# Merge stage of a hybrid trunk layer: row sums kept in DRAM after the first quarter, another product order, gate sums one round earlier

## The chip, the cores and the metric

One core of a Trainium2 chip runs the whole layer as one program. The metric is the device time of one execution in microseconds (us), lower is better. The engines are named as in the profile: PE (TensorE), PEld (its weight loads), DVE (VectorE), ACT (ScalarE), POOL (GpSimd) and SP (SyncE), whose queue issues nearly all DMAs of the stage.

## What is computed

The layer normalises and modulates the tokens, mixes them, and sends them through a mixture of experts. The change touches one step of the mixer, the merge of its two branches:

```
gates = sigmoid(proj[..., 3*D_HYENA + 4*D_RET:])
g_hy, g_ret = split(gates, 2)
merged = g_hy * (y_hy @ w_hy_o) + g_ret * (y_ret @ w_ret_o)
```

`proj` is `h @ w_in`, so the two gates are a product of the normalised tokens `h` (2176 tokens, 1024 channels) with 2048 columns of `w_in`. The product with `w_out` and the experts follow.

## The kernel before, in words

`phase_merge` makes `merged` in 16 rounds. Tokens are halved into two lots of 1088, and a round takes 272 tokens of each. The output channels are cut into 4 quarters of 256, and a quarter takes 4 rounds (`r // 4` is the quarter `c`, `r % 4` the block `b`). The gate product of a round is a 2 by 2 block product (halves of channels by halves of tokens), done with seven products in place of eight, as Winograd's form of Strassen's scheme: sums of weight blocks S1 to S4, sums of row blocks t1 to t4, and sums of results (U3, c11, c12, c22 in the code). The row blocks are `b11, b21, b12, b22` (tiles `hT6_*`, 544 KB each), and `t1 = b12 - b11`, `t2 = b22 - t1`, `t3 = b22 - b12`, `t4 = b21 - t2`; t3 is written over b12 and t4 over b21.

A round is a row of 11 chunks on PE. Chunks 0 to 6 are the seven products in the order of the list `PRODUCTS`, chunks 7 to 10 the four branch projections (y0 to y3 here). Every chunk is 24 matmuls of 272 columns: two output banks p = 0, 1, four steps of the inner dimension, three matmuls each, because every fp32 operand is split into a high and a low part. ACT makes the high part of the rows of a chunk (`split_rows`, L2129), DVE the low part (L2212), three chunks ahead of PE, in a ring of four slots: the slot of chunk n is filled again for chunk n + 4. The weights of a quarter are split in the same way in the last round of the quarter before (`split_gates`, L2136 and L2217; projections L2141 and L2223).

Results leave the banks in three ways: ACT copies a product that is still needed (`copied`, L2153), DVE adds a copy to a bank (c11 L2229, c12 L2235, c22 L2239), and DVE multiplies a projection by its gate (`merged`, L2248, L2253, L2255). The banks are shared: products 0, 2, 4 and 6 go to one pair (`out_a`), 3 and 5 to another (`out_d`), so PE waits for the copy or sum that empties a bank. POOL makes the four row sums of each round (L2312 to L2321), two differences of results per round (L2342) and, in block b = 2, the four sums of the next quarter's weights (L2327 to L2333). Each engine executes its own instruction list in order and waits on semaphores; the order is written out by hand in the loops `for n in range(CHUNKS)`. SP's list is in order too: a wait in it holds back every later DMA.

Of the kernel before, what the change touches and what calls it, by code (L numbers as in the profile page):

```python
# [9 lines left out]
ALU = mybir.AluOpType  # L10
# [1889 lines left out]
def phase_merge(nc, d, s):  # L1900
# [9 lines left out]
    PRODUCTS = [(A11, "b11"), (A12, "b21"), (S2, "t2"), (S4, "b22"), (S3, "t3"), (S1, "t1"), (A22, "t4")]  # L1910
    with ExitStack() as ctx:
# [17 lines left out]
        V, P1, P3, U3, D = range(5)  # L1929
# [13 lines left out]
        hld = {n: sem(f"ld_hT_{n}") for n in ("b11", "b21", "b12", "b22")}  # L1943
# [6 lines left out]
        SUMS = {S1: 1, S2: 2, S4: 3, S3: 4}  # L1950
# [3 lines left out]
        GD = counted("pool_sums", ["d0", "d1"])  # L1954
        AC = counted("act_sums", [f"{n}{p}" for n in ("p1", "v", "p3", "u3") for p in range(2)])
        AG = counted("act_gates", [f"g{n}{p}" for n in range(3) for p in range(2)])
        VC = counted("dve_sums6", ["c110", "c111", "c120", "c220", "c121", "c221"])
# [13 lines left out]
        with nc.Block() as block:  # L1971
            @block.sync
            def _(sp):
                had(sp, st)

                def load_h(r, name):
                    k, t = int(name[1]) - 1, int(name[2]) - 1
                    at = tokens(r)[t]
                    sp.dma_start(hT[name][:], d["hT"][:, HK * k:HK * k + HK, at:at + BW]).then_inc(hld[name], 16)

# [34 lines left out]
                for r in range(ROUNDS):  # L2015
# [22 lines left out]
                    if b == 1 and c + 1 < QUARTERS:  # L2038
# [13 lines left out]
            def _(pe):  # L2052
# [10 lines left out]
                for r in range(ROUNDS):  # L2063
                    c = r // NB
                    for j, (a, rows) in enumerate(PRODUCTS):
# [1442 lines left out]
```

## Time and profile before

| | |
|---|---|
| median of 3 runs | 3356.8 us (3356.57 to 3357.61) |
| profiled execution | 3348.86 us, span 3347.1 us |
| PE busy | 3115.5 us, 93% of the span |
| DVE, ACT, POOL busy | 1917.5, 1442.3, 708.9 us |
| DMA | 601.81 MB, mean 180 GB/s |
| mean granted TensorE clock | 0.961 |
| merge stage on PE | first matmul at 1187.2 us, last at 1758.3 us |

Times inside the span are counted from its start. "Idle before" in a row of the timeline is the time in which the engine did nothing ahead of that instruction, and behind the arrow stands what ended it. Matmuls overlap in the pipeline, so the distance of two starts, not the duration of one, is what a matmul costs.

### The profile page before, as it was taken

How to read it: one execution, taken by the hardware profiler on the slowest of the kernel's cores; microseconds unless marked ns; L12 is line 12 of the kernel's file. 1: busy time of each engine (PE TensorE's matmuls, PEld its weight loads, DVE VectorE, ACT ScalarE, POOL GpSimd, SP SyncE). 2: the span in 40 equal slices, each digit the busy share in tenths (PEclk: the TensorE clock that was granted, in tenths of full speed). 3: DMA queues.
4: the chain of work that ended last, by engine and by line, in shares of the span. 5: the costliest groups of instructions: out<-in, count | busy, mean ns of one | idle time of the engine just before them, and what ended most of it. 6: DMA issues, size and time to landing. Idle time of an engine off the chain costs nothing. (4 is left out here: it accounts for less than half of the span.)

```text
span 3347.1 us, 55237 instructions
## 1 busy us (share of the span) xinstructions
PE 3115.5 (93%) x20775; PEld 2697.0 (81%) x20775; DVE 1917.5 (57%) x3101; ACT 1442.3 (43%) x2164; POOL 708.9 (21%) x514
## 2 busy tenths in 40 slices
PE   7899999899989769999997994999999999999995
PEld 2488888799845769999996773999999999899995
DVE  5523322433345579898975557665666555566556
ACT  4743343332234045555544541444444444444445
POOL 1011111000033236365430003122111111122122
PEclk9999999999989789999998995999999999999997
DMA  8733332422299855645536543565555555566666
GB/s 331 256 119 116 104 109 87 149 62 62 62 361 350 277 182 167 192 143 173 154 104 210 168 152 119 176 212 203 193 198 183 191 179 178 181 208 201 206 215 261
DMA packets 335464, 601.81 MB, mean 180 GB/s; under 512 B 27577, under 2 KB 215225, under 8 KB 331082
## 3 DMA queue, kind: packets, MB, share of 16 engines
q1 hardware_dynamic: 309279, 539.50, 47.7%
q0 software_dynamic: 16992, 54.88, 5.5%
q10 hardware_dynamic: 8976, 4.46, 0.4%
q8 instruction: 147, 2.41, 0.3%
q14 instruction: 70, 0.57, 0.0%
HBM read 470.10 MB, written 128.64 MB: 179 GB/s over the span
## 5 line engine op out<-in xcount | busy, mean ns | idle before, releaser
L71 PE MATMUL experts_bank<-experts_xT_high,experts_w_high_gu 128*128 128x272 f32 x2048 | 598.1, 292 | 7.2 <-DVE experts_w_low_gu L3246 5.5
L73 PE MATMUL experts_bank<-experts_xT_high,experts_w_low_gu 128*128 128x272 f32 x2048 | 591.7, 289 | 0.0
L72 PE MATMUL experts_bank<-experts_xT_low,experts_w_high_gu 128*128 128x272 f32 x2048 | 589.8, 288 | 0.0
L71 PEld LDWEIGHTS experts_bank<-experts_xT_high,experts_w_high_gu 128*128 128x128 f32 x2048 | 386.5, 189 | 18.7 <-issue 12.3
L72 PEld LDWEIGHTS experts_bank<-experts_xT_low,experts_w_high_gu 128*128 128x128 f32 x2048 | 387.5, 189 | 4.0
L73 PEld LDWEIGHTS experts_bank<-experts_xT_high,experts_w_low_gu 128*128 128x128 f32 x2048 | 386.3, 189 | 0.0
L3246 DVE TENSOR_TENSOR experts_w_low_gu<-experts_w_raw_gu,experts_w_high_gu 128x1024 fp32r<-128x1024 f32 x256 | 302.7, 1218 | 11.6 <-ACT experts_w_high_gu L3030 11.6
L2058 PE MATMUL merge_bank<-merge_rows_high,merge_w_gates_high 128*128 128x272 f32 x896 | 261.5, 292 | 29.8 <-DVE merge_rows_low L2212 23.4
L3030 ACT ACTIVATE experts_w_high_gu<-experts_w_raw_gu 128x1024 fp32r<-128x1024 f32 x256 | 257.0, 1045 | 13.3 <-DMA experts_w_raw_gu<-in_w_stream 13.3
L2060 PE MATMUL merge_bank<-merge_rows_high,merge_w_gates_low 128*128 128x272 f32 x896 | 260.3, 291 | 0.0
L2059 PE MATMUL merge_bank<-merge_rows_low,merge_w_gates_high 128*128 128x272 f32 x896 | 259.7, 290 | 0.0
L3385 POOL TENSOR_TENSOR experts_spare<-experts_spare 128x1 f32<-128x1 f32 x46 | 52.3, 1147 | 925.8 <-DVE experts_ye L3348 770.9
L71 PE MATMUL experts_bank<-experts_w_high_d,experts_hid_high 128*128 128x512 f32 x512 | 203.1, 397 | 5.4 <-DVE experts_hid_low L3324 5.4
L73 PE MATMUL experts_bank<-experts_w_high_d,experts_hid_low 128*128 128x512 f32 x512 | 203.9, 398 | 0.0
L72 PE MATMUL experts_bank<-experts_w_low_d,experts_hid_high 128*128 128x512 f32 x512 | 202.9, 396 | 0.0
L3318 DVE TENSOR_TENSOR experts_full<-experts_bank,experts_act_g 128x256 f32<-128x256 f32 x128 | 54.3, 424 | 251.0 <-issue 145.0
L2058 PEld LDWEIGHTS merge_bank<-merge_rows_high,merge_w_gates_high 128*128 128x128 f32 x896 | 170.2, 190 | 31.7 <-issue 31.7
L71 PE MATMUL hyin_pz<-hyin_hT_high,hyin_w_high 128*128 128x436 f32 (+1 forms) x480 | 176.1, 367 | 14.2 <-DVE hyin_hT_low L1381 14.2
L72 PE MATMUL hyin_pz<-hyin_hT_low,hyin_w_high 128*128 128x436 f32 (+1 forms) x480 | 172.9, 360 | 0.0
L73 PE MATMUL hyin_pz<-hyin_hT_high,hyin_w_low 128*128 128x436 f32 (+1 forms) x480 | 172.8, 360 | 0.0
L2059 PEld LDWEIGHTS merge_bank<-merge_rows_low,merge_w_gates_high 128*128 128x128 f32 x896 | 170.2, 190 | 0.0
L2060 PEld LDWEIGHTS merge_bank<-merge_rows_high,merge_w_gates_low 128*128 128x128 f32 x896 | 169.9, 190 | 0.0
(423 smaller groups left out, 7391.3 us busy)
## 6 DMA issues: line engine op xcount, KB each, us to landing
experts_w_raw_gu<-in_w_stream SPq DMA_DIRECT2D x256, 512.0 KB
experts_w_raw_d<-in_w_stream SPq DMA_DIRECT2D x128, 512.0 KB, 6.1
merge_hT_b<-scratch_hT SPq DMA_DIRECT2D x64, 544.0 KB, 5.1
filters_wm<-in_w_mod SPq DMA_DIRECT2D x12, 2048.0 KB, 11.3
merge_y<-scratch_yhy SPq DMA_DIRECT2D x32, 544.0 KB, 4.1
merge_y<-scratch_yret SPq DMA_DIRECT2D x32, 544.0 KB, 4.2
x_early<-in_xs SPq DMA_DIRECT2D x17, 512.0 KB, 5.3
scratch_hT<-tokens_hT SPq DMA_DIRECT2D x17, 512.0 KB, 4.2
```

The costliest lines, as they stand in the source:

```text
L71: pe.matmul(out, lhs[0], rhs[0], start=start, stop=False)
L72: pe.matmul(out, lhs[0], rhs[1], start=False, stop=False)
L73: return pe.matmul(out, lhs[1], rhs[0], start=False, stop=stop)
L2058: pe.matmul(out, high, rh[:, w, q, :], start=not onto and q == 0, stop=False, skip_group_check=onto)
L2059: pe.matmul(out, high, rl[:, w, q, :], start=False, stop=False, skip_group_check=onto)
L2060: mm = pe.matmul(out, low, rh[:, w, q, :], start=False, stop=q == HK - 1, skip_group_check=onto)
L3030: act.activation(wh[kind][:, n % RINGS[kind], :], raw[kind][:, r, :], ACT.Copy).then_inc(*AW.inc(name))
L3246: v.tensor_tensor(wl[kind][:, w, :], raw[kind][:, n % STAGES[kind], :], wh[kind][:, w, :].bitcast(F32), ALU.subtract).then_inc(*VW.inc(name))
L3318: v.tensor_tensor(full[:, f % 2, :], pu[:, 0:CAP], act_g[:, 0:CAP], ALU.mult).then_inc(*VG.inc(f"m{f}"))
L3385: g.tensor_tensor(spare[:, column:column + 1], spare[:, 0:1], spare[:, 0:1], ALU.add)\
```

## The change

The order of the products becomes b11, b21, t2, t1, t3, t4, b22: t1 (with S1) moves in front of t3, and b22 (with S4) goes last. With it U3 is needed right after chunk 4, c22 is a sum of a bank and U3 that is made after chunk 4 and empties the bank for chunk 6, and POOL's two differences (L2342) and ACT's copy of P3 go away. t4 has a tile of its own.

Row sums are made in the four rounds of quarter 0 only. SP stores them to a DRAM scratch (`row_sums`) and loads them back in rounds 4 to 15, where b12 is not loaded any more. In quarter 0 POOL makes t1 to t4 (t1 and t2 of round 0: DVE). The weight sums of the next quarter are loaded at the end of block 0 in place of block 1; POOL's list is now: two weight sums of quarter 0, the row sums of rounds 0 to 3, then the weight sums of quarters 1, 2 and 3.

```diff
-    PRODUCTS = [(A11, "b11"), (A12, "b21"), (S2, "t2"), (S4, "b22"), (S3, "t3"), (S1, "t1"), (A22, "t4")]
+    PRODUCTS = [(A11, "b11"), (A12, "b21"), (S2, "t2"), (S1, "t1"), (S3, "t3"), (A22, "t4"), (S4, "b22")]
+    USE = {rows: n for n, (a, rows) in enumerate(PRODUCTS)}
...
+                def load_sum(r, name):
+                    sp.wait_ge(tst[name], 16 * NB)
+                    sp.dma_start(hT[name][:], d["row_sums"][r % NB, SUMMED.index(name)]).then_inc(hld[name], 16)
...
                     if more:
-                        sp.wait_ge(VH.sem, VH.at(r, "c0"))
-                        sp.wait_ge(GT.sem, GT.at(r, "t1"))
+                        sp.wait_ge(VH.sem, VH.at(r, "c1"))
+                        if r < NB:
+                            sp.wait_ge(GT.sem, GT.at(r, "t4"))
                         load_h(r + 1, "b11")
-                        sp.wait_ge(GT.sem, GT.at(r, "t3"))
-                        sp.wait_ge(VH.sem, VH.at(r, "c4"))
+                        load_h(r + 1, "b21")
+                    if r < NB:
+                        for name in SUMMED:
+                            sp.dma_start(d["row_sums"][r, SUMMED.index(name)], hT[name][:]).then_inc(tst[name], 16)
+                    for name in SUMMED if more and r + 1 >= NB else ():
+                        sp.wait_ge(VH.sem, VH.at(r, f"c{USE[name]}"))
+                        load_sum(r + 1, name)
+                    if more:
+                        sp.wait_ge(VH.sem, VH.at(r, "c6"))
                         load_h(r + 1, "b22")
-                        load_h(r + 1, "b12")
-                        sp.wait_ge(VH.sem, VH.at(r, "c6"))
-                        load_h(r + 1, "b21")
+                        if r + 1 < NB:
+                            sp.wait_ge(tst["t3"], 16 * r + 16)
+                            load_h(r + 1, "b12")
...
-                    if b == 1 and c + 1 < QUARTERS:
+                    if b == 0 and c + 1 < QUARTERS:
...
                             elif j == 5:
-                                pe.wait_ge(AC.sem, AC.at(r, f"p3{p}"))
-                                out = out_d(p)
-                            else:
                                 pe.wait_ge(AC.sem, AC.at(r, f"u3{p}"))
                                 out = out_a(p)
+                            else:
+                                pe.wait_ge(VC.sem, VC.at(r, f"c22{p}"))
+                                out = out_d(p)
...
+                def c22(r, p):
+                    v.wait_ge(AC.sem, AC.at(r, f"u3{p}"))
+                    v.wait_ge(PS.sem, PS.at(r, f"s3{p}"))
+                    v.wait_ge(VM.sem, VM.at(r - 1, ("m1", "r1")[p]))
+                    v.tensor_tensor(gate[:, p, 3, :], out_d(p), copy[:, p, U3, :], ALU.add).then_inc(*VC.inc(f"c22{p}"))
...
-                summed(S4, A12, S2, ALU.subtract, ready=((w_sum, 2),))
-                summed(S3, A11, A21, ALU.subtract, ready=((w_sum, 3),))
+                v.wait_ge(hld["b11"], 16)
+                v.wait_ge(hld["b12"], 16)
+                v.tensor_tensor(hT["t1"][:], hT["b12"][:], hT["b11"][:], ALU.subtract).then_inc(*GT.inc("t1"))
+                v.wait_ge(hld["b22"], 16)
+                v.wait_ge(GT.sem, GT.at(0, "t1"))
+                v.tensor_tensor(hT["t2"][:], hT["b22"][:], hT["t1"][:], ALU.subtract).then_inc(*GT.inc("t2"))
...
                             elif n == 5:
+                                c22(r, p)
+                            elif n == 6:
                                 c12(r, p)
-                                c22(r, p)
...
+                gate_sums(0)
+                for r in range(NB):
+                    row_sums(r)
+                for c in range(1, QUARTERS):
+                    gate_sums(c)
```

Untouched stands ACT's list of round 0: at n = 4 it splits the rows of chunk 7, then the second projection's weights (`split_projections(0, 1)`), and only then come the copies of U3.

Three places show how instructions move. The first is DVE's list from the first round's weights on (`w_gates` are the raw weights, `hT6_*` the row blocks; the row sums lack in the old list, POOL made them). Before:

```order
L2262 TENSOR_TENSOR merge_w_gates<-merge_w_gates 128x1024 x4
L2217 TENSOR_TENSOR merge_w_gates_low<-merge_w_gates,merge_w_gates_high 128x1024
L2212 TENSOR_TENSOR merge_rows_low<-merge_hT6_t2,merge_rows_high 128x1088
L2217 TENSOR_TENSOR merge_w_gates_low<-merge_w_gates,merge_w_gates_high 128x1024
L2212 TENSOR_TENSOR merge_rows_low<-merge_hT6_b22,merge_rows_high 128x1088
```

With the change:

```order
L2273 TENSOR_TENSOR merge_w_gates<-merge_w_gates 128x1024 x2
L2283 TENSOR_TENSOR merge_hT6_t1<-merge_hT6_b12,merge_hT6_b11 128x1088
L2286 TENSOR_TENSOR merge_hT6_t2<-merge_hT6_b22,merge_hT6_t1 128x1088
L2226 TENSOR_TENSOR merge_w_gates_low<-merge_w_gates,merge_w_gates_high 128x1024
L2221 TENSOR_TENSOR merge_rows_low<-merge_hT6_t2,merge_rows_high 128x1088
L2226 TENSOR_TENSOR merge_w_gates_low<-merge_w_gates,merge_w_gates_high 128x1024
L2221 TENSOR_TENSOR merge_rows_low<-merge_hT6_t1,merge_rows_high 128x1088
```

DVE makes t1 and t2 in the place of two weight sums, which went to POOL.

The second place is ACT's list of round 0 from n = 3 on (`w_y` are the projections' weights, L2153 and now L2164 the copies out of the banks). Before:

```order
L2129 ACTIVATE merge_rows_high<-merge_hT6_b21 128x1088
L2153 ACTIVATE merge_sums<-merge_bank6 128x272 x2
L2129 ACTIVATE merge_rows_high<-merge_y6 128x1088
L2141 ACTIVATE merge_w_y_high<-merge_w_y 128x1024
L2153 ACTIVATE merge_sums<-merge_bank6 128x272 x2
```

With the change:

```order
L2145 ACTIVATE merge_rows_high<-merge_hT6_b22 128x1088
L2145 ACTIVATE merge_rows_high<-merge_y6 128x1088
L2157 ACTIVATE merge_w_y_high<-merge_w_y 128x1024
L2164 ACTIVATE merge_sums<-merge_bank6 128x272 x2
L2145 ACTIVATE merge_rows_high<-merge_y6 128x1088 x2
```

One pair of copies (P3) is gone; the other (U3) stays behind the projection's split, and what waits for it on PE is now chunk 5, not chunk 6.

The third place is POOL's list from the row sums of round 2 or 3 to the first weight sums (t1 of a round is the first row). Before:

```order
L2316 TENSOR_TENSOR merge_hT6_b12<-merge_hT6_b22,merge_hT6_b12 128x1088
L2327 TENSOR_TENSOR merge_w_gates<-merge_w_gates 128x1024
L2329 TENSOR_TENSOR merge_w_gates<-merge_w_gates 128x1024
L2331 TENSOR_TENSOR merge_w_gates<-merge_w_gates 128x1024
L2333 TENSOR_TENSOR merge_w_gates<-merge_w_gates 128x1024
L2321 TENSOR_TENSOR merge_hT6_b21<-merge_hT6_b21,merge_hT6_t2 128x1088
L2342 TENSOR_TENSOR merge_sums<-merge_sums 128x272 x2
```

With the change:

```order
L2329 TENSOR_TENSOR merge_hT6_t1<-merge_hT6_b12,merge_hT6_b11 128x1088
L2333 TENSOR_TENSOR merge_hT6_t2<-merge_hT6_b22,merge_hT6_t1 128x1088
L2336 TENSOR_TENSOR merge_hT6_b12<-merge_hT6_b22,merge_hT6_b12 128x1088
L2342 TENSOR_TENSOR merge_hT6_t4<-merge_hT6_b21,merge_hT6_t2 128x1088
L2349 TENSOR_TENSOR merge_w_gates<-merge_w_gates 128x1024
L2351 TENSOR_TENSOR merge_w_gates<-merge_w_gates 128x1024
L2353 TENSOR_TENSOR merge_w_gates<-merge_w_gates 128x1024
L2355 TENSOR_TENSOR merge_w_gates<-merge_w_gates 128x1024
```

The weight sums of quarter 1 stand behind the last row sums of quarter 0; behind them POOL's list holds only the weight sums of quarters 2 and 3.

## Rows read from the trace of the kernel before

**Rows 1.** Stretches: length, busy by engine (PE, PEld, DVE, ACT, POOL), clock, DMA.

```profile
1290.00:1323.00 33.00, 31.06 (x245) 30.68 (x244) 32.80 (x26) 18.52 (x27) 22.70 (x7) 1.00 0.40 119
1323.00:1357.00 34.00, 30.80 (x232) 30.32 (x232) 32.47 (x28) 19.45 (x26) 17.29 (x6) 0.95 0.45 132
1390.00:1423.00 33.00, 33.00 (x264) 33.00 (x263) 26.65 (x24) 17.04 (x25) 14.13 (x6) 1.00 0.81 231
```

**Rows 2.** Timeline of PE, merge stage: start, duration, idle before and its end.

```profile
1207.04 0.56 PE L2058 MATMUL merge_bank<-merge_rows_high,merge_w_gates_high 128*128 128x272 f32 x1 [12.14 <-DVE merge_rows_low L2212]
1221.62 0.36 PE L2058 MATMUL merge_bank<-merge_rows_high,merge_w_gates_high 128*128 128x272 f32 x1 [0.56 <-ACT merge_sums L2153]
...
1309.33 0.29 PE L2060 MATMUL merge_bank<-merge_rows_high,merge_w_gates_low 128*128 128x272 f32 x1
1310.64 0.36 PE L2058 MATMUL merge_bank<-merge_rows_high,merge_w_gates_high 128*128 128x272 f32 x1 [1.02 <-issue]
1314.82 0.36 PE L2058 MATMUL merge_bank<-merge_rows_high,merge_w_gates_high 128*128 128x272 f32 x1 [0.92 <-issue]
1335.67 0.36 PE L2058 MATMUL merge_bank<-merge_rows_high,merge_w_y_high 128*128 128x272 f32 x1 [2.45 <-issue]
1341.01 0.37 PE L2058 MATMUL merge_bank<-merge_rows_high,merge_w_y_high 128*128 128x272 f32 x1 [0.75 <-DVE merge_m L2248]
1451.22 0.36 PE L2058 MATMUL merge_bank<-merge_rows_high,merge_w_gates_high 128*128 128x272 f32 x1 [1.01 <-issue]
```

**Rows 3.** Timeline of POOL: its train around round 3, and two late rounds.

```profile
1286.64 2.53 POOL L2312 TENSOR_TENSOR merge_hT_t<-merge_hT_b 128x1088 f32<-128x1088 f32 x1
...
1309.36 3.58 POOL L2321 TENSOR_TENSOR merge_hT_b<-merge_hT_b,merge_hT_t 128x1088 f32<-128x1088 f32 x1
...
1706.13 2.28 POOL L2342 TENSOR_TENSOR merge_sums<-merge_sums 128x272 f32<-128x272 f32 x2 [13.98 <-ACT merge_sums L2153]
...
1739.42 2.28 POOL L2342 TENSOR_TENSOR merge_sums<-merge_sums 128x272 f32<-128x272 f32 x2 [13.98 <-ACT merge_sums L2153]
```

**Rows 4.** Timelines of DVE, POOL, ACT and SP in round 0.

```profile
1194.47 10.12 DVE L2262 TENSOR_TENSOR merge_w_gates<-merge_w_gates 128x1024 f32<-128x1024 f32 x4 [4.11 <-DMA merge_w_gates<-in_w_gates]
...
1205.65 1.28 DVE L2212 TENSOR_TENSOR merge_rows_low<-merge_hT_t,merge_rows_high 128x1088 fp32r<-128x1088 f32 x1
1214.56 1.22 DVE L2223 TENSOR_TENSOR merge_w_y_low<-merge_w_y,merge_w_y_high 128x1024 fp32r<-128x1024 f32 x1
...
1195.38 3.46 POOL L2316 TENSOR_TENSOR merge_hT_b<-merge_hT_b 128x1088 f32<-128x1088 f32 x1
1198.80 3.46 POOL L2321 TENSOR_TENSOR merge_hT_b<-merge_hT_b,merge_hT_t 128x1088 f32<-128x1088 f32 x1
...
1199.95 1.06 ACT L2136 ACTIVATE merge_w_gates_high<-merge_w_gates 128x1024 fp32r<-128x1024 f32 x1 [10.91 <-DVE merge_w_gates L2262]
1220.13 1.06 ACT L2141 ACTIVATE merge_w_y_high<-merge_w_y 128x1024 fp32r<-128x1024 f32 x1 [2.13 <-DMA merge_w_y<-in_w_ret_o]
...
1215.81 1.22 SPq L1996 DMA_DIRECT2D merge_w_y<-in_w_ret_o  x2
```

**Rows 5.** Timelines of ACT, DVE and PE around chunk 5 of the last round.

```profile
1740.46 0.40 ACT L2153 ACTIVATE merge_sums<-merge_bank 128x272 f32<-128x272 f32 x1 [1.11 <-PE merge_bank L2060]
...
1741.89 1.29 DVE L2212 TENSOR_TENSOR merge_rows_low<-merge_y,merge_rows_high 128x1088 fp32r<-128x1088 f32 x1 [1.73 <-ACT merge_rows_high L2129]
1743.10 0.43 DVE L2235 TENSOR_TENSOR merge_gate<-merge_bank,merge_sums 128x272 f32<-128x272 f32 x1
1743.29 0.29 PE L2058 MATMUL merge_bank<-merge_rows_high,merge_w_gates_high 128*128 128x272 f32 x1
```

**Rows 6.** DMA issues of the merge stage: count, KB each, median us to landing.

```profile
merge_hT_b<-scratch_hT SPq DMA_DIRECT2D x60, 544.0 KB, 4.9
merge_y<-scratch_yret SPq DMA_DIRECT2D x32, 544.0 KB, 4.2
merge_w_gates<-in_w_gates SPq DMA_DIRECT2D x26, 256.0 KB, 5.5
```

More of the change, by code:

```diff
@@ L1920, in phase_merge @@
         rl = sb("rows_low", [P, RING, HK, BW], F32R)
-        hT = {n: sb(f"hT6_{n}", [P, HK, BW]) for n in ("b11", "b21", "b12", "b22", "t1", "t2")}
-        hT["t3"], hT["t4"] = hT["b12"], hT["b21"]
-        copy = sb("sums", [P, 2, 5, BW])
+        hT = {n: sb(f"hT6_{n}", [P, HK, BW]) for n in ("b11", "b21", "b12", "b22", "t1", "t2", "t4")}
+        hT["t3"] = hT["b12"]
+        copy = sb("sums", [P, 2, 3, BW])
         gate = sb("gate", [P, 2, 4, BW])
@@ L1928, in phase_merge @@
         bank = pb("bank6", [P, 8, 512])
-        V, P1, P3, U3, D = range(5)
+        V, P1, U3 = range(3)
+        SUMMED = ["t1", "t2", "t3", "t4"]
         def out_a(p):
@@ L1942, in phase_merge @@
         wld = sem("ld_wy")
-        hld = {n: sem(f"ld_hT_{n}") for n in ("b11", "b21", "b12", "b22")}
+        hld = {n: sem(f"ld_hT_{n}") for n in ("b11", "b21", "b12", "b22", "t1", "t2", "t3", "t4")}
+        tst = {n: sem(f"st_{n}") for n in SUMMED}
         yld = [sem(f"ld_y{k}") for k in range(YRING)]
@@ L1953, in phase_merge @@
         GT = counted("pool_rows", ["t1", "t2", "t3", "t4"])
[L1954 to L1955 removed]
+        AC = counted("act_sums", [f"{n}{p}" for n in ("p1", "v", "u3") for p in range(2)])
         AG = counted("act_gates", [f"g{n}{p}" for n in range(3) for p in range(2)])
[L1957 removed]
+        VC = counted("dve_sums6", ["c110", "c111", "c220", "c221", "c120", "c121"])
         VM = counted("dve_merge", ["m0", "m1", "r0", "a0", "r1", "a1"])
@@ L2144, in copied @@
                 def copied(r, j, p):
-                    name, slot, src = {0: ("p1", P1, out_a), 2: ("v", V, out_a), 3: ("p3", P3, out_d), 4: ("u3", U3, out_a)}[j]
+                    name, slot, used = {0: ("p1", P1, "c11"), 2: ("v", V, "c12"), 4: ("u3", U3, "c22")}[j]
                     act.wait_ge(PS.sem, PS.at(r, f"s{j}{p}"))
-                    if name == "p1":
-                        act.wait_ge(VC.sem, VC.at(r - 1, f"c11{p}"))
-                    elif name == "v":
-                        act.wait_ge(VC.sem, VC.at(r - 1, f"c12{p}"))
-                    else:
-                        act.wait_ge(GD.sem, GD.at(r - 1, f"d{p}"))
-                    act.activation(copy[:, p, slot, :], src(p), ACT.Copy).then_inc(*AC.inc(f"{name}{p}"))
+                    act.wait_ge(VC.sem, VC.at(r - 1, f"{used}{p}"))
+                    act.activation(copy[:, p, slot, :], out_a(p), ACT.Copy).then_inc(*AC.inc(f"{name}{p}"))
                 def sigmoid(r, n, p):
@@ L2160, in sigmoid @@
                     elif n == 1:
-                        act.wait_ge(VC.sem, VC.at(r, f"c22{p}"))
-                        at = gate[:, p, 2:4, :]
-                        act.activation(at, at, ACT.Sigmoid).then_inc(*AG.inc(f"g1{p}"))
-                    else:
-                        act.wait_ge(PS.sem, PS.at(r, f"s6{p}"))
-                        act.wait_ge(VM.sem, VM.at(r - 1, ("m0", "r0")[p]))
-                        act.activation(gate[:, p, 1, :], out_a(p), ACT.Sigmoid).then_inc(*AG.inc(f"g2{p}"))
+                        act.wait_ge(PS.sem, PS.at(r, f"s5{p}"))
+                        act.wait_ge(VM.sem, VM.at(r - 1, ("m0", "r0")[p]))
+                        act.activation(gate[:, p, 1, :], out_a(p), ACT.Sigmoid).then_inc(*AG.inc(f"g1{p}"))
+                    else:
+                        act.wait_ge(VC.sem, VC.at(r, f"c12{p}"))
+                        at = gate[:, p, 2:4, :]
+                        act.activation(at, at, ACT.Sigmoid).then_inc(*AG.inc(f"g2{p}"))
                 for n in range(3):
@@ L2187, in _ @@
                                 sigmoid(r, 0, p)
-                        if n == 6:
+                        if n in (6, 7):
                             for p in range(2):
-                                sigmoid(r, 1, p)
-                            for p in range(2):
-                                sigmoid(r, 2, p)
+                                sigmoid(r, n - 5, p)
                         if b == NB - 1 and c + 1 < QUARTERS:
@@ L2301, in _ @@
             def _(g):
-                for steps in (GT, GD):
-                    steps.give(g)
+                GT.give(g)
                 def rows(name):
```

74 lines of the change are left out of this document (34 added, 40 removed).

## Prediction, made before the changed kernel ran

> **What bounds the kernel now.** I read the merge stage in three views. The stretches first: in a quiet stretch of 33 us PE is busy for all of it, 264 matmuls, while DVE is busy 26.65 us and POOL 14.13; in the two stretches around round 3 PE lacks 1.9 and 3.2 us, and the second has a granted clock of 0.95 [rows 1]. So the stage is PE's, but for holes. Two late rounds stand 33.29 us apart on POOL [rows 3], which is 264 matmuls at 0.126 us, so a quiet round has no hole to win. The timeline of PE then names the holes [rows 2]: 12.14 us ahead of chunk 2 of round 0, 0.56 ahead of its chunk 6, and four in round 3 (1.02, 0.92, 2.45, 0.75). Rounds 7 and 11 repeat them: the same hole of round 3 and of round 7 stands at 1310.64 and 1451.22, 140.58 us apart, and four rounds at 33.29 are 133.16, so one turn of a quarter loses 7.4 us in all, with the low clock behind the largest hole and 0.2 us of restart at each. Three turns: 22 us, 0.7% of the time. That is all there is to win here, beside the start.
>
> The holes at a turn come from DVE. Its subtraction of 1088 elements takes 1.28 us alone [rows 4] and mostly longer beside POOL. The start shows how: DVE's first weight sum is issued at 1194.47, POOL's t3 and t4 at 1195.38 and 1198.80 take 3.46 each, DVE's second sum is through at 1199.95, when ACT takes it, and four sums need 10.12 us [rows 4]. This fits one rule to the tenth: the two take turns, one instruction each, DVE about 1.15 (1.28 less the overlap with the next) and POOL about 2.4 us (its shortest row reads 2.53, rows 3). Before round 3 POOL works from 1286.64 to 1312.94 without a break, eight sums [rows 3], and DVE, which then also splits the next weights, falls behind.
>
> **Rounds 7 and 11.** With no row sums, POOL has nothing to do there. DVE has some 28 us of work in the 33, so the four holes go, but not all: see the new wait, which is longest here. ACT copies U3 0.19 us after PE has gone over to chunk 5 (1740.46 against a start of 1740.27, that is 1743.29 less 24 times 0.126), DVE's split of chunk 8 ends and its next addition starts at 1743.10, lasts 0.43, and chunk 6 is due at 1743.29 [rows 5]. In the old list that addition was c12, and nobody needed it soon. Now it is c22, and chunk 6 waits for it. From the end of a DVE subtraction to PE takes 0.1 us (1206.93 to 1207.04, rows 4 and 2). So chunk 6 starts at 1743.63: 0.34 late, 0.41 with the restart. In a turn ACT first splits a weight (1.06) and DVE too, between chunk 4 and the split of chunk 8, which adds 1.1: 1.5 us. Gain of rounds 7 and 11: 2 × (7.4 − 1.5) = **−11.8 us**.
>
> **The quiet rounds** (1, 2, 4 to 6, 8 to 10, 12 to 15: twelve) pay 0.41 each: **+4.9 us**. POOL's row sums of quarter 0 start only when b12 has landed, after that split in each round, so they don't add to it.
>
> **Round 0.** The weights that DVE waits for land as before (the same DMAs in the same order), at 1194.47. POOL is now idle until S2 is there, so S1, S2 and t1 run alone, to 1198.0. From there POOL has four sums (S3, S4, t3, t4), and they take turns with DVE: t2 ends at 1201.6, the split of S2's weights at 1205.15, the split of t2 at 1208.75. Chunk 2 starts at 1208.85 in place of 1207.04: 1.8 late. POOL's t4 holds DVE up once more, to 1211.15; the nine operations that follow took 8.85 us before (1206.93 to the end of the row at 1214.56), so the split of the first projection is through at 1220.0 in place of 1215.78 [rows 4]. SP waits for it to load the second projection, ACT waits for that load 4.3 us later (1215.81 to 1220.13), splits it, and only then copies U3. Before, PE got its copy at 1221.62, 5.84 us behind DVE's split, and it was chunk 6 that waited, 0.56 us [rows 2]. The low clock behind the 12.14 cost 1.7: from 1207.04 to the due start of chunk 6, 1220.90, went 13.86 us for 96 matmuls of 0.126. Now it is **chunk 5** that waits, due at 1208.85 + 72 × 0.126 + 1.7 = 1219.6, and the copy is there at 1225.85: a hole of 6.2 us, with as much low clock behind it. Chunk 7 then starts at 1225.85 + 48 × 0.126 + 1.7 = 1233.6, before at 1221.62 + 3.03 = 1224.65: **+8.9 us**. The bounds: 6.5 if POOL's t4 doesn't catch DVE. Further on, SP now issues four stores and waits for t3's store before it loads b12 and y3. In the slot of y3's load there are 0 to 3 us of delay for chunk 10; I take **+1.5**.
>
> **Round 3.** The weight sums of quarter 1 are loaded early, but stand behind the row sums of round 3 in POOL's list. These wait for b12, loaded after the split of chunk 6 of round 2 and 4.9 us under way [rows 6]. That puts the train of eight at 15.3 to 14 us ahead of round 3, at 3.29 each as before (26.3 for eight) its end 11 to 12.3 us into the round, against 9.5 before (1312.94 less the round's start, 1309.46 − 48 × 0.126 = 1303.41). DVE is later by the same 1.5 to 2.8, and the first two holes (1.9) grow by that; the third becomes one of about 2.2 ahead of chunk 6, since c22 has no slack while DVE catches up. With restarts and two spells of low clock: 8.4 to 10 in place of 7.4, **+1.5**.
>
> **Rounds 5 and 9.** Eight loads of weights now go out behind the split of chunk 10, an estimated 8.5 us ahead of the round; at 0.6 each on SP [rows 4] and 5.5 under way [rows 6] the last lands 2 to 3 us into it. Four POOL sums of 2.4 in turns with DVE last until 16 or so. DVE's split of chunk 8 is ready at 16.7. It waits between 0 and 2.4 us, and chunk 6 with it; I take 0.7 each, **+1.4**, as the train mostly just ends.
>
> The extra 48 loads and 16 stores of 544 KB (12 loads fewer) add some 50 GB/s to a queue that moves 231 in the fullest stretch [rows 1]; they are issued a round ahead, I count nothing. The end of the stage moves everything behind it by the sum.
>
> **Sum:** −11.8 + 4.9 + 8.9 + 1.5 + 1.5 + 1.4 = +6.4 us. On the profiled execution that is 3348.86 + 6.4 = 3355.3; that execution is 8 us below the median, and the same shift on the median 3356.8 gives **3363.2 us**. From bounds: 6.5, 0, 1, 0 give about −0.5 + 0 = 3356; 8.9, 3, 3 and 4.8 with two spells of low clock give +15, 3372. A measurement of this kernel tells 0.2% (6.7 us) from no change, so the forecast lies just inside, at the bound.
>
> **Rivals.**
> A, DVE keeps its turn (the other side). If a queue with the next instruction ready holds on to the memory path, DVE runs S1, S2, t1, t2 and both splits in one go: chunk 2 at 1201.8, the projection's split at 1210.6, chunk 5 at 1216.4, chunk 7 at 1224.1, 0.5 earlier than before. Then −0.5 and no 1.5: 6.4 − 9.4 − 1.5 = −4.5, 3352.3. It decides at one point, whether S3 gets in between t1 and t2. Against it stands the row of 10.12, where four ready sums of DVE did not go through in one go [rows 4]. The Trainium skill, "SBUF — State Buffer", section "Who interferes with whom", says that an operation of VectorE with two inputs in SBUF and one of GpSimd block each other fully, and that whichever issues first has the path for its whole instruction; that bears out the lock, which this trace shows in 3.46 for 2.4, but does not say who is next, and the row says: the other one. 14%.
> B, the wait for c22 is hidden: PE accepts the wait late enough that 0.34 us don't show. The holes of about 1 us show in full, so little speaks for it. −4.9, 3358.3. 12%.
> C, the DMA queue. In quarters 1 to 3 seven loads of row blocks in place of four stand ahead of y3, which is issued about 6.5 us before ACT needs it and takes 4.2 [rows 6]. From 6.5 us on each us more costs a us in up to twelve rounds; with the full collision in rounds 5 and 9 (+7 with the clock), 3371 to 3376, say 3373. The queue moved 231 GB/s without a hole [rows 1], against it. 18%.
> D, the early weight sums do take effect in round 3 as well (POOL's row sums through sooner): then round 3 loses 1.5 like the others, 3355.8. POOL's list speaks against it. 5%.
>
> **How the numbers follow.** My forecast has 51%. Half of it lies above the bound (0.25), the rest within (0.26). A gives 0.08 faster, with some other small gain beside it, and 0.06 same, B and D 0.16 same and 0.01 slower, C 0.17 slower and 0.01 same. Faster 0.08, same 0.49, slower 0.43. The range 3351 to 3375 holds the forecast with its bounds, B, D, most of A and most of C.
>
> **What would show it.** Round 0: a PE hole of about 6 us ahead of its chunk 5, ended by ACT's copy. A hole of 0.05 to 0.4 us (listed from the modelled end of a matmul) ahead of chunk 6 in every round, ended by DVE's c22. Rounds 7 and 11: one hole of 1.1 to 1.3 at the same place and none at chunks 2, 3, 8 and 10. Round 3: holes at chunks 3 and 6. POOL still but for weight sums after round 3. Wrong, if round 0's hole is under 3 us, if the quiet rounds stand 33.29 us apart, or if PE waits for rows whose loads are late.

## The result, and the profile after

The changed kernel takes 3362.61 us (median of 11 runs, 3355.36 to 3366.11), the kernel before, timed beside it, 3355.56 (11 runs, 3351.09 to 3357.61). The ratio is 1.002, with a 95% interval of 1.0012 to 1.0029: slower by 7 us, at the bound of what a measurement tells. The forecast was 3363.2.

The profiled execution of before lies 6.7 us under its median, that of the change (3362.49) on its own. So the two traces are compared by the merge stage alone, from here on called the stage: from the first matmul of the merge to the first of the stage behind it (L71). That is 582.30 us before (1187.21 to 1769.51) and 590.54 now (1187.50 to 1778.04): **+8.2 us**. The rest of the difference between the two spans lies in code that is the same in both.

The page, totals; busy time, share of the span, instructions (1917.5, 1442.3 and 708.9 us of DVE, ACT and POOL before):

```profile
span 3360.7 us, 55145 instructions
PE 3117.1 (93%) x20775; PEld 2697.3 (80%) x20775; DVE 1834.6 (55%) x3101; ACT 1432.4 (43%) x2132; POOL 518.4 (15%) x434
merge_hT_t<-scratch_row_sums SPq DMA_DIRECT2D x36, 544.0 KB, 6.5
```

POOL lost a quarter of its work and DVE 83 us, and the time rose. The stretches say why (columns as in [rows 1]: length, busy by engine, clock, DMA share, GB/s):

```profile
1208.18:1224.45 16.27, 11.86 (x73) 11.67 (x73) 15.00 (x13) 10.06 (x14) 2.27 (x1) 0.81 0.23 61
1224.45:1232.00 7.55, 7.55 (x49) 7.55 (x50) 4.46 (x6) 2.83 (x5) 0.00 (x0) 0.79 1.02 365
1299.23:1332.23 33.00, 27.93 (x216) 27.33 (x216) 27.44 (x17) 13.60 (x18) 25.40 (x8) 1.00 0.52 170
1332.23:1366.00 33.77, 29.61 (x219) 29.26 (x220) 28.47 (x33) 20.17 (x27) 0.00 (x0) 0.95 0.67 236
1514.46:1548.22 33.76, 33.53 (x265) 33.34 (x265) 24.09 (x24) 16.63 (x24) 12.68 (x4) 1.00 0.87 265
```

In the quiet round of the last row DVE has 24.09 us where [rows 1] had 26.65, yet the round takes 33.76 instead of 33.29, and PE is idle for 0.23 of it. What PE waits for stands in its timeline (start, duration, idle before and its end; compare [rows 2]):

```profile
1208.18 0.56 PE L2072 MATMUL merge_bank<-merge_rows_high,merge_w_gates_high 128*128 128x272 f32 x1 [11.76 <-DVE merge_rows_low L2221]
1224.45 0.56 PE L2072 MATMUL merge_bank<-merge_rows_high,merge_w_gates_high 128*128 128x272 f32 x1 [4.41 <-ACT merge_sums L2164]
1231.95 0.29 PE L2072 MATMUL merge_bank<-merge_rows_high,merge_w_y_high 128*128 128x272 f32 x1
1242.30 0.36 PE L2072 MATMUL merge_bank<-merge_rows_high,merge_w_y_high 128*128 128x272 f32 x1 [1.10 <-DVE merge_m L2259]
1252.90 0.36 PE L2072 MATMUL merge_bank<-merge_rows_high,merge_w_gates_high 128*128 128x272 f32 x1 [0.92 <-issue]
1321.73 0.36 PE L2072 MATMUL merge_bank<-merge_rows_high,merge_w_gates_high 128*128 128x272 f32 x1 [1.08 <-issue]
1327.93 0.36 PE L2072 MATMUL merge_bank<-merge_rows_high,merge_w_gates_high 128*128 128x272 f32 x1 [2.94 <-issue]
1332.47 0.36 PE L2072 MATMUL merge_bank<-merge_rows_high,merge_w_gates_high 128*128 128x272 f32 x1 [1.28 <-issue]
1337.85 0.36 PE L2072 MATMUL merge_bank<-merge_rows_high,merge_w_gates_high 128*128 128x272 f32 x1 [2.12 <-DVE merge_rows_low L2221]
1342.91 0.36 PE L2072 MATMUL merge_bank<-merge_rows_high,merge_w_gates_high 128*128 128x272 f32 x1 [1.79 <-DVE merge_gate L2244]
1412.11 0.36 PE L2072 MATMUL merge_bank<-merge_rows_high,merge_w_gates_high 128*128 128x272 f32 x1 [0.41 <-DVE merge_gate L2244]
1480.71 0.36 PE L2072 MATMUL merge_bank<-merge_rows_high,merge_w_gates_high 128*128 128x272 f32 x1 [1.31 <-DVE merge_gate L2244]
1514.46 0.36 PE L2072 MATMUL merge_bank<-merge_rows_high,merge_w_gates_high 128*128 128x272 f32 x1 [0.23 <-DVE merge_gate L2244]
```

The last two rows, ended by c22 (L2244) at chunk 6 of rounds 7 and 8, are the pattern: the 0.23 stands in every quiet round but round 5 (0.41), and 1.31 and 1.32 in rounds 7 and 11, where the kernel before had four holes each. Rows two and three are the starts of chunks 5 and 7 of round 0; the loss at the start lies ahead of them.

### The profile page after: what moved, and what is told of

Read it like the earlier page. It is cut to its first block and busy times, and to the rows that moved or that the text cites. A ratio compares the mean times of both kernels' runs of the same rounds, so it can differ in the third digit from the quotient of the medians.

```text
span 3360.7 us, 55145 instructions
## 1 busy us (share of the span) xinstructions
PE 3117.1 (93%) x20775; PEld 2697.3 (80%) x20775; DVE 1834.6 (55%) x3101; ACT 1432.4 (43%) x2132; POOL 518.4 (15%) x434
## 5 line engine op out<-in xcount | busy, mean ns | idle before, releaser
L71 PE MATMUL experts_bank<-experts_xT_high,experts_w_high_gu 128*128 128x272 f32 x2048 | 598.0, 292 | 7.0 <-DVE experts_w_low_gu L3260 5.5
L71 PEld LDWEIGHTS experts_bank<-experts_xT_high,experts_w_high_gu 128*128 128x128 f32 x2048 | 386.3, 189 | 18.4 <-issue 12.3
L71 PE MATMUL experts_bank<-experts_w_high_d,experts_hid_high 128*128 128x512 f32 x512 | 203.0, 397 | 5.7 <-DVE experts_hid_low L3338 5.7
L71 PE MATMUL hyin_pz<-hyin_hT_high,hyin_w_high 128*128 128x436 f32 (+1 forms) x480 | 176.5, 368 | 13.8 <-DVE hyin_hT_low L1381 13.8
## 6 DMA issues: line engine op xcount, KB each, us to landing
filters_wm<-in_w_mod SPq DMA_DIRECT2D x12, 2048.0 KB, 11.8
```

The lines of the kernel that those rows point to most:

```text
L71: pe.matmul(out, lhs[0], rhs[0], start=start, stop=False)
```

## The experiments

Each kernel was timed beside the kernel before. The stage is from one trace each (two traces of the change: 590.54 and 590.95). All start from the change but for the two marked "before". Two traces of the same kernel differ by 0.4 us, so a difference of that size in the last column says nothing.

| kernel | median us | ratio to before (95%) | stage us |
|---|---|---|---|
| e1_u3_first | 3364.45 | 1.0026 (1.0017 to 1.0035) | 590.92 |
| e2_c22_first | 3355.99 | 1.0000 (0.9991 to 1.0008) | 582.44 |
| e3_gate_sums_first | 3361.85 | 1.0016 (1.0006 to 1.0026) | 590.09 |
| e5_before_gates_early (before) | 3349.92 | 0.9982 (0.9973 to 0.9991) | 577.22 |
| e6_round0 | 3356.18 | 0.9995 (0.9986 to 1.0005) | 584.12 |
| e7_half_sums | 3361.51 | 1.0018 (1.0009 to 1.0027) | 588.86 |
| e8_together | 3343.35 | 0.9964 (0.9950 to 0.9977) | 573.85 |
| e9_before_halves (before) | 3343.92 | 0.9967 (0.9955 to 0.9979) | 573.52 |
| e10_spaced | 3339.48 | 0.9954 (0.9941 to 0.9967) | 568.91 |
| e11_no_reload | 3363.89 | 1.0020 (1.0011 to 1.0028) | 590.39 |
| e12_start | 3341.76 | 0.9958 (0.9946 to 0.9970) | 568.74 |
| e0_after (the change again) | 3363.60 | 1.0023 (1.0014 to 1.0033) | 590.95 |

**Round 0: the copy of U3 ahead of the projection's weights.** On ACT and on DVE:

```diff
-                        if r == 0 and n in (2, 4):
-                            split_projections(0, n // 2 - 1)
+                        if r == 0 and n in (2, 6):
+                            split_projections(0, n // 4)
```

> The change with one move in round 0: the second projection's weights are split at n = 6 in place of n = 4, so ACT copies U3 ahead of it. Theory (U3 behind that split is what chunk 5 of round 0 waits for): the hole of 4.41 us ahead of chunk 5 goes. But the load of y3 lands at 1239.08 whatever PE does, so chunk 10, now due some 6 us earlier, still can't start before about 1241.6: of the 6 us gained at chunk 5 only 0.5 to 1 reach the end of the round. Time of the change less 1 us, 3361 to 3363. Rival (the late copy alone costs the round its 7 us): 3356. Rival (the added DMAs cost the time, wherever PE waits): the hole at chunk 5 goes and one as long comes back at chunk 10.

Not a microsecond was gained, and the sign of the second rival came: the hole at chunk 5 is gone, but PE's timeline of e1_u3_first has one of 5.19 at chunk 10. ACT's timeline says what was late there:

```profile
1241.34 0.57 PE L2072 MATMUL merge_bank<-merge_rows_high,merge_w_y_high 128*128 128x272 f32 x1 [5.19 <-DVE merge_m L2259]
...
1238.13 1.11 ACT L2145 ACTIVATE merge_rows_high<-merge_y 128x1088 fp32r<-128x1088 f32 x1 [12.80 <-DMA merge_y<-scratch_yret]
...
1223.90 8.93 SPq L1981 DMA_DIRECT2D merge_hT_b<-scratch_hT  x2
1232.87 0.54 SPq L1989 DMA_DIRECT2D merge_y<-scratch_yret  x1
```

SP's list is in order: b12's load, the second of the third row, waits for t3's store, and y3's load, which needs nothing of that, goes out at 1232.87 and lands 5.3 us later. DVE in turn stands behind y3's split, and its `merge_m` with it.

Whether the late y3 or the added DMAs as such cost the time, this run can't tell. e6_round0 keeps the edit of e1 and takes y3's wait out of the way as well: the second projection's load goes behind the stores of round 0, and the wait for t3's store with b12's load behind the load of y3.

```diff
-                sp.wait_ge(y_dve, 1)
-                projections(0, 1)
...
+                    if r == 0:
+                        sp.wait_ge(y_dve, 1)
+                        projections(0, 1)
...
-                        if r + 1 < NB:
-                            sp.wait_ge(tst["t3"], 16 * r + 16)
-                            load_h(r + 1, "b12")
...
+                    if r + 1 < NB:
+                        sp.wait_ge(tst["t3"], 16 * r + 16)
+                        load_h(r + 1, "b12")
```

> The change with round 0 mended in three places: the second projection's weights split at n = 6 (as in the run with that alone), y3 loaded ahead of SP's wait for t3's store, and the load of that projection issued behind the stores of round 0 in place of ahead of them. Theory (round 0 loses first to U3 behind the projection's split, then to y3 behind t3's store, which is why the first mend alone gave nothing): the holes of 4.41, 1.10 and 0.92 us go, with 0.7 of restarts and 1.7 of low clock; a hole of about 1.2 ahead of chunk 6 stays, from c22. Stage 583 to 585 us in place of 590.5 (first matmul of the merge to first matmul of the next stage), time 3355 to 3357. Rival (the holes follow from the added DMAs as such): the holes move to later chunks again and the stage stays at 590.

584.12: 6.4 less than the change, where the edit of e1 alone gave nothing, with the same DMAs. So the holes came from the order in SP's list and ACT's, not from the added DMAs as such; which of SP's two moves counts was not shown. In round 0 one hole of 1.38 us (at chunk 6, 1222.81, ended by c22) is left behind the first one of 13.44.

**The wait for c22 in every round.** In the change the two additions stand behind the split of chunk 8, DVE ahead of the 0.23 us at 1514.46:

```profile
1512.67 1.29 DVE L2221 TENSOR_TENSOR merge_rows_low<-merge_y,merge_rows_high 128x1088 fp32r<-128x1088 f32 x1 [1.84 <-ACT merge_rows_high L2145]
1513.88 0.78 DVE L2244 TENSOR_TENSOR merge_gate<-merge_bank,merge_sums 128x272 f32<-128x272 f32 x2
```

The edit turns DVE's list of n = 5 round:

```diff
+                        if n == 5:
+                            for p in range(2):
+                                c22(r, p)
                         if ahead[0] < ROUNDS: split_rows(*ahead)
...
-                            elif n == 5:
-                                c22(r, p)
```

> The change with DVE's list turned round at n = 5: c22 ahead of the split of chunk 8's rows. Theory: c22 is ready 1.2 us before that split's input is, so the hole of 0.23 us ahead of chunk 6 goes in every quiet round (0.47 us each with the restart, 12 rounds: 5.6), in rounds 7 and 11 it falls from 1.3 to under 0.3 (1.2 each), in round 3 it shrinks too: -8 to -9.5 us against the change, about 3354. Rival (PE would wait at chunk 6 for something else, the rows or the weights): the holes stay and the time is that of the change, 3362.6. Rival (the split of chunk 8 is late in turn): holes move to chunk 8.

As expected: 8.1 us off the stage, and no hole at chunk 6 in any of the quiet rounds, nor in 7 and 11. PE's next idle time after round 3 is the end of the stage. By medians it is 6.6 us against the first timing of the change and 7.6 against the second (e0_after). The edit is the place of two additions of 0.43 us in one list, nothing else.

**Round 3: is it the number of POOL's sums ahead of it?** e3 puts the four weight sums ahead of the row sums of round 3, which was to end the train of eight before it could hurt:

```diff
                 for r in range(NB):
+                    if r == NB - 1:
+                        gate_sums(1)
                     row_sums(r)
-                for c in range(1, QUARTERS):
+                for c in range(2, QUARTERS):
```

> The change with POOL's list altered in one place: the weight sums of quarter 1 stand ahead of the row sums of round 3, not behind. Theory: the loss of round 3 (about 11.9 us between chunk 6 of round 2 and of round 4, less two quiet rounds) is the train of eight POOL sums that b12 of round 3 starts late. With four sums left in it round 3 becomes like rounds 7 and 11, 1.55 us: -10 us, 3352 to 3354; round 2 may pay up to 2.4 us for the sums that moved into it. Rival (round 3 is slow because of stores and late loads, not POOL): 3362 as before, with the same holes.

A miss: 0.4 us instead of 10, about as much as two traces of one kernel differ by. Round 3 is now like round 7 (one hole of 1.32), but the train of eight (eight sums of POOL without a break) stands a round earlier. POOL's timeline of e3_gate_sums_first:

```profile
1272.41 2.54 POOL L2329 TENSOR_TENSOR merge_hT_t<-merge_hT_b 128x1088 f32<-128x1088 f32 x1 [20.43 <-DMA merge_hT_b<-scratch_hT]
...
1284.64 3.47 POOL L2349 TENSOR_TENSOR merge_w_gates<-merge_w_gates 128x1024 f32<-128x1024 f32 x1
...
1294.38 2.75 POOL L2355 TENSOR_TENSOR merge_w_gates<-merge_w_gates 128x1024 f32<-128x1024 f32 x1
```

PE gets its holes there, from the end of round 1 into round 2, where no weights are split: 0.79 at 1279.56, 2.95 at 1292.16, 1.43 at 1298.37. So the splits are not needed to make DVE late; the train does it. Two halves, then, a round apart:

```diff
-                def gate_sums(c):
+                def gate_sums(c, first=True, last=True):
...
-                    if c:
+                    if c and first:
...
+                    if not last:
+                        return
...
                     row_sums(r)
-                for c in range(1, QUARTERS):
+                    if r in (1, 2):
+                        gate_sums(1, r == 1, r == 2)
+                for c in range(2, QUARTERS):
```

> The change with the weight sums of quarter 1 cut in two on POOL: S1 and S2 behind the row sums of round 1, S3 and S4 behind those of round 2. Theory (a train of eight POOL sums without a break puts DVE so far behind that PE waits, in whichever round it falls, with or without the split of weights; a train of six doesn't, or little): round 3 becomes like rounds 7 and 11, 1.55 us, rounds 1 and 2 pay at most 3 us together. Stage 580 to 584 us in place of 590.5, time 3352 to 3355. Rival (POOL's work in quarter 0 costs the same wherever it stands, as moving all four did, 590.1): stage 588 to 591.

The rival's case: 588.86, 1.7 less than the change. Round 3 is down to one hole of 1.79, but round 1 has 3.66 at 1258.51, where six sums now meet DVE. All mends in one kernel (e6, e2 and these halves):

> The change with all of it: round 0 mended in three places, c22 ahead of the split of chunk 8, the weight sums of quarter 1 in two halves. Theory: what is left are the start of round 0 (12 us and its low clock) and under 0.5 us in rounds 7 and 11; the gains add, for the holes lie in different rounds: stage 564 to 568 us, time 3336 to 3341, some 16 to 20 us under the kernel before. Rival (one loss hides another): over 572 us, over 3345.

573.85, 16.7 less than the change. That is above the 564 to 568 expected, but not because one loss hides another: the parts as measured, 6.4 (e6), 8.1 (e2) and 1.7 (e7), add up to 16.2, and it was the halves that gave less than expected. What is left behind the start is 2.96 in round 1 and smaller holes in 2 and 3. DVE and POOL of e8_together, ahead of that hole at 1248.83:

```profile
1238.88 3.63 DVE L2222 TENSOR_TENSOR merge_rows_low<-merge_hT_t,merge_rows_high 128x1088 fp32r<-128x1088 f32 x1
1242.44 0.71 DVE L2265 TENSOR_TENSOR merge_part<-merge_bank,merge_gate 128x544 f32<-128x544 f32 x1
1243.18 2.18 DVE L2267 TENSOR_TENSOR merge_m<-merge_m,merge_part 128x544 f32<-128x544 f32 x1
1245.29 3.44 DVE L2222 TENSOR_TENSOR merge_rows_low<-merge_hT_t,merge_rows_high 128x1088 fp32r<-128x1088 f32 x1
...
1238.34 3.02 POOL L2344 TENSOR_TENSOR merge_hT_t<-merge_hT_b,merge_hT_t 128x1088 f32<-128x1088 f32 x1
1241.75 3.03 POOL L2351 TENSOR_TENSOR merge_w_gates<-merge_w_gates 128x1024 f32<-128x1024 f32 x1 [0.38 <-DMA merge_w_gates<-in_w_gates]
1244.86 2.73 POOL L2353 TENSOR_TENSOR merge_w_gates<-merge_w_gates 128x1024 f32<-128x1024 f32 x1
```

The half train joins the row sums just where DVE also multiplies results by gates. `merge_m`, with both inputs in SBUF, the memory that POOL works on too, takes 2.18 instead of 0.72, the split 3.44 instead of 1.28, while `merge_part`, which reads a bank, keeps its 0.71. If place, not number, is the cause, the same sums in the middle of the round cost little. On top of e8:

```diff
                     if r in (1, 2):
+                        g.wait_ge(VH.sem, VH.at(r, "c6"))
                         gate_sums(1, r == 1, r == 2)
```

> The version with all mends, and before each half of quarter 1's weight sums POOL waits until DVE has split chunk 6 of that round. Theory (what counts is how many POOL sums meet DVE between chunk 7 of a round and chunk 4 of the next, where DVE also multiplies by the gates; in the middle of a round two sums cost nothing): the holes of 2.96 us in round 1 and 0.79 in round 2 go; those of round 3 (3.7 in all) stay, for four row sums still fall there. Stage 568 to 570 us in place of 573.9, time 3338 to 3341. Rival (the number of POOL sums in a round counts, not their place): stage 573 to 575.

As expected, 4.9 us less with the same instructions. The same stretch of e10_spaced, DVE, POOL and the first of the holes that are left behind the start:

```profile
1245.69 0.71 DVE L2265 TENSOR_TENSOR merge_part<-merge_bank,merge_gate 128x544 f32<-128x544 f32 x1
1246.43 0.72 DVE L2267 TENSOR_TENSOR merge_m<-merge_m,merge_part 128x544 f32<-128x544 f32 x1
1247.08 1.28 DVE L2222 TENSOR_TENSOR merge_rows_low<-merge_hT_t,merge_rows_high 128x1088 fp32r<-128x1088 f32 x1
...
1253.39 3.28 DVE L2222 TENSOR_TENSOR merge_rows_low<-merge_y,merge_rows_high 128x1088 fp32r<-128x1088 f32 x1 [0.33 <-ACT merge_rows_high L2146]
...
1253.14 2.38 POOL L2351 TENSOR_TENSOR merge_w_gates<-merge_w_gates 128x1024 f32<-128x1024 f32 x1 [8.52 <-DVE merge_rows_low L2222]
...
1245.87 0.36 PE L2073 MATMUL merge_bank<-merge_rows_high,merge_w_gates_high 128*128 128x272 f32 x1 [1.16 <-issue]
```

The sums hold DVE up in the middle of the round too (3.28 at 1253.39), but PE has no hole there: ahead of that split it was DVE that waited, 0.33 for ACT. This kernel has the lowest median of the study. Small holes stay in rounds 1 to 3; behind round 3 PE has none up to the end of the stage.

**The early sums in the old kernel.** Its own order of products, the loads of weights at b = 0, and the sums at b = 1:

```diff
-                    if b == 1 and c + 1 < QUARTERS:
+                    if b == 0 and c + 1 < QUARTERS:
...
-                    if b == 2 and c + 1 < QUARTERS:
+                    if b == 1 and c + 1 < QUARTERS:
```

> The kernel before with one part of the change alone: next weights loaded in block 0 and summed in block 1, nothing else. Theory: the first two holes of a turn (1.02, 0.92) are owed to POOL's train of eight sums alone and move one round forward with it; the last two (2.45, 0.75) and the low clock arise where the train meets DVE's split of the weights, and go. -5 us a turn, -15 in all against the kernel before, 3340 to 3345; if row sums and P3 differences alone still make DVE late in the turn, -5 to -10. Rival (the turns are slow because DVE has 28 us of work in 33 there, with or without the weight sums): no gain, 3355.

577.22, 5.1 less than before: a third of the 15 expected, and the lower end of what was expected if row sums alone still make DVE late. In each turn the 2.45 at chunk 9 is gone, chunk 10 has 1.83, and 1.01 and 0.91 stand a round earlier. With S1 and S2 at b = 1 and S3 and S4 at b = 2 (`if b in (1, 2)`, loads at b = 0):

> The kernel before with the next weights loaded in block 0, S1 and S2 of the next quarter made in block 1, S3 and S4 in block 2, nothing else. Theory: with the train cut from eight sums to six the holes of 1.0 and 0.9 at chunks 2 and 3 go (they stayed, one round earlier, with all four in block 1), three times 2.4 us; the hole of 1.8 ahead of the last projection in the turn stays or grows by up to 2. Stage 570 to 574 us in place of 577.2 with all four in block 1 and 582.3 before, time 3343 to 3347. Rival (any POOL sum ahead of the turn costs PE): 577 or more.

573.52, as expected, with 1.43 and 2.10 left at chunks 9 and 10 of a turn. So a few lines in the old kernel, without a scratch in DRAM, without 48 reloads and with all of POOL's old work, give as much as the change with the mends of e8.

**The reloads.** e11 drops the 48 loads of stored sums and ACT's wait for them; the products of later quarters then take the sums that lie in the tiles, so the kernel leaves out the loads but no work of an engine, and its output is not the layer's.

> The change without the 48 loads of row sums in quarters 1 to 3: the products of those quarters take the sums that the last round of quarter 0 left (the output of those rounds is not the sum of their own rows), all engine work is the same. Theory (these loads are issued a round ahead and cost PE nothing): stage 590 to 591 us, time that of the change within 2 us. Rival (the added DMA traffic delays other loads): stage and time shorter by more than 3 us, with holes gone that loads ended.

590.39 against 590.54: they cost nothing that can be seen, though one takes 6.5 us from issue to landing (the page's last line above, which has 36 of them).

**The start.** On top of e10: POOL is held until DVE has split t2 of round 0, and the row sums of round 0 stand between S3 and S4.

```diff
+                g.wait_ge(VH.sem, VH.at(0, "c2"))
                 gate_sums(0)
```

> The spaced version with POOL held back at the start until DVE has split t2 of round 0, and its first sums in the order S3, t3, t4, S4. Theory (POOL and DVE take turns, one instruction each, so POOL's four sums delay chunk 2 by some 7 us at the start): chunk 2 starts 12.3 to 13 us behind the first weights' landing less 6 to 7, the hole ahead of it falls from 12.3 to 5 or 6 us; chunks 4 and 5 wait for POOL's late sums, 2 to 4 us in all. Stage 3 to 5 us shorter than the spaced version's. Rival (DVE's own work sets the start): the hole stays above 10 us.

A miss. The hole at chunk 2 did fall from 13.31 to 8.21, but it now ends on a copy of ACT, which stands in ACT's list behind the splits of t1 and its weights, and a new hole of 3.69 comes at 1214.05 ahead of chunk 4, again ended by a copy: ACT had waited for the row sum that POOL now makes later (1.39 us, at 1211.57). Chunk 4 itself then takes 5.58 us at a granted clock of 0.50, where e10 has 3.03 at 1.00. Of the gain 0.2 us is left, less than two traces of one kernel differ by. That this start can't be made shorter was not shown, only that this way does not.

> The change itself once more, on the same chip as the other three: 3361 to 3364 us, stage 590.5 us, holes as in its first profile; it says how far a stage repeats.

The same kernel timed once more: 3363.60, stage 590.95, and the same holes but in two places: round 3 has none at chunk 4 and 1.02 at chunk 5 (1.28 and 2.12 above, for the same length of the round within 0.1 us), and round 5 has the 0.23 of the other rounds.

## Why the prediction was right

By its own steps, on the stage:

| step | predicted | measured |
|---|---|---|
| round 0 to chunk 7 | +8.9 | +7.0 |
| y3, behind t3's store | +1.5 | +2.6 |
| quiet rounds | +4.9 | +5.6 |
| rounds 7 and 11 | −11.8 | −11.7 |
| round 3 | +1.5 | +4.5 |
| rounds 5 and 9 | +1.4 | +0.2 |
| sum | +6.4 | +8.2 |

Round 0: from the first matmul to chunk 7, 44.45 us (1187.50 to 1231.95) against 37.44 (1187.21 to 1224.65). Quiet: twelve times 33.76 − 33.29. Rounds 7 and 11: each still loses 1.55 of 7.4 (34.84 long). Round 3: from 1299.23 to 1378.18 go 78.95, less two rounds of 33.29 and 0.47 of round 4, 11.9, against 7.4. The line of y3 is what is left of 8.2: 1.3 of it ahead of chunk 10 of round 0, 1.2 ahead of chunk 2 of round 1; both holes are gone in e6.

**Round 0** went as told. DVE and POOL of the change (compare [rows 4]):

```profile
1196.66 1.28 DVE L2283 TENSOR_TENSOR merge_hT_t<-merge_hT_b 128x1088 f32<-128x1088 f32 x1
1198.05 3.24 DVE L2286 TENSOR_TENSOR merge_hT_t<-merge_hT_b,merge_hT_t 128x1088 f32<-128x1088 f32 x1
1201.21 3.38 DVE L2226 TENSOR_TENSOR merge_w_gates_low<-merge_w_gates,merge_w_gates_high 128x1024 fp32r<-128x1024 f32 x1
1204.51 3.57 DVE L2221 TENSOR_TENSOR merge_rows_low<-merge_hT_t,merge_rows_high 128x1088 fp32r<-128x1088 f32 x1
...
1196.92 3.22 POOL L2353 TENSOR_TENSOR merge_w_gates<-merge_w_gates 128x1024 f32<-128x1024 f32 x1 [54.47 <-DVE merge_w_gates L2273]
1200.22 3.29 POOL L2355 TENSOR_TENSOR merge_w_gates<-merge_w_gates 128x1024 f32<-128x1024 f32 x1
1203.47 3.46 POOL L2336 TENSOR_TENSOR merge_hT_b<-merge_hT_b 128x1088 f32<-128x1088 f32 x1
...
1219.27 1.22 SPq L2002 DMA_DIRECT2D merge_w_y<-in_w_ret_o  x2
...
1222.96 1.06 ACT L2157 ACTIVATE merge_w_y_high<-merge_w_y 128x1024 fp32r<-128x1024 f32 x1 [3.55 <-DMA merge_w_y<-in_w_ret_o]
```

One of DVE, one of POOL, in turn; chunk 2 starts at 1208.18 (forecast 1208.85) and chunk 5 at 1224.45 (1225.85), its hole of 4.41 (forecast 6.2) ended by ACT's copy behind the projection's split. The step was 1.9 too long: the split of the first projection was through 0.8 earlier, the second's load took 3.7 us (1219.27 to 1222.96) and not the 4.3 of the row of before, the low clock cost 1.5 and not 1.7, and the first matmul came 0.3 later. Rival A fell here: S3 did get in between t1 and t2, and t2 took 3.24.

**The quiet rounds and 7 and 11** came out as worked: the wait for c22 shows in full (0.47 a round, forecast 0.41), so rival B fell, and e2 shows that it was this wait. **Rival C** fell in e11; PE did wait for a late load in one place, y3 in round 0, but that is in the sum as a term of its own. **Rival D** fell with the holes of round 3.

**Round 3 was mis-sized**, 4.5 for 1.5. The prediction let b12's load go out behind the split of chunk 6 of round 2 and so put the train "15.3 to 14 us ahead of round 3". SP's own list, of which it had counted the stores only in round 0, put it later:

```profile
1289.06 1.06 SPq L2035 DMA_DIRECT2D scratch_row_sums<-merge_hT_t  x2
1290.16 0.83 SPq L2035 DMA_DIRECT2D scratch_row_sums<-merge_hT_b  x1
1291.03 0.78 SPq L2035 DMA_DIRECT2D scratch_row_sums<-merge_hT_t  x1
1293.40 5.89 SPq L1981 DMA_DIRECT2D merge_hT_b<-scratch_hT  x2
...
1304.32 2.54 POOL L2329 TENSOR_TENSOR merge_hT_t<-merge_hT_b 128x1088 f32<-128x1088 f32 x1 [20.03 <-DMA merge_hT_b<-scratch_hT]
...
1326.76 3.32 POOL L2355 TENSOR_TENSOR merge_w_gates<-merge_w_gates 128x1024 f32<-128x1024 f32 x1
```

b12 goes out at the end of the fourth row, near 1299.3, when t3's store is through, and POOL starts 5.0 us later. Round 3 starts at 1314.43, so the train begins 10 us ahead of it and ends 15.7 into it (1330.08), not 11 to 12.3. Five holes came, at chunks 2 to 6 (1.08, 2.94, 1.28, 2.12 and 1.79); the prediction had three, at chunks 2, 3 and 6. In rounds 5 and 9 the opposite: 0.41 in round 5 and nothing beyond the 0.23 in round 9. The mechanism was right, and the same code of round 5 shows it from run to run: POOL's first weight sum, which waits for its load, starts 18.2 us behind chunk 6 of round 4 in e0_after, 18.5 here, 19.0 in e7 and 19.5 in e3, and the hole ahead of chunk 6 of round 5 is 0.23, 0.41, 0.96 and 1.48. From there on each us that the weights land later costs a us.

So the waits were right and sizes were off both ways: −1.9 in round 0 and −1.2 in rounds 5 and 9 against +3.0 in round 3, +1.1 for y3 and +0.7 in the quiet rounds. That they nearly cancel, and the total is closer than its parts, is luck. One sum of the prediction is off by itself: its lower bounds add up to +0.6, not −0.5; the range holds both.

The prediction put the holes at a turn down to the train of eight together with the split of the next weights. That the splits are needed fell in e3, and that a train of six does little harm fell in e7. What stands, by e10: the same sums cost 4.9 us more between chunk 7 of a round and chunk 4 of the next than in its middle.

## What to carry to other kernels

A sum that nobody waited for may become the one that empties a bank when products are reordered: look at what stands ahead of it in its engine's list, since moving two additions ahead of one split was worth 8 us of the stage here. A hole that is taken away comes back at the next late thing in the same in-order list (e1), so follow SP's waits too before counting a gain. And less work on an engine that is not the bound gives nothing by itself: DVE was 83 us and POOL 190 us less busy and the kernel slower, while the old kernel's weight sums in two halves, elsewhere in the same lists (e9), made its stage 8.8 us shorter.

## What the hardware showed

DVE and POOL take turns over whole instructions when both have work ready on the same memory: t1 takes 1.28 us on DVE with POOL not yet in, the next three operations 3.24 to 3.57; a POOL sum takes 2.38 when it has the path at once (e10, 1253.14) and up to 3.6 in the train. The Trainium skill, "SBUF — State Buffer", section "Who interferes with whom", has the lock between an operation of VectorE with two inputs in SBUF and one of GpSimd that reads SBUF, and these rows agree with it. That a queue with the next instruction ready does not keep the path, but gives the other one its turn, is what these rows add. An operation of DVE that reads a bank is not held: `merge_part` keeps 0.71 in the middle of the train.

A low granted clock stands behind the large holes: 0.81 behind 11.76 us of idle, again 0.79 behind 4.41, where 48 matmuls took 7.5 us in place of 6.05. These are means of the two levels, 1.2 and 2.4 GHz; chunk 4 of round 0 in e12 ran wholly at the lower one (0.50, 24 matmuls in 5.58 us). In round 3 the clock still reads 1.00 from 1327.93 to 1342.91, behind holes of 2.94, 1.28 and 2.12, and 0.76 from there to 1350.00, behind one more of 1.79.
